# Hybrid decoder block on eight cores: activations with channels on partitions throughout, and a new order of units

## The diff under test

x and the output are laid out by chunk with channels on partitions (the host rearranges them), so that nothing is transposed. All five norms are computed the same way (the conv part has 512 channels, so its Ln takes a factor 2, and its squares pass through ybf instead of the two sq buffers): ScalarE squares a tile of 128 channels by 512 tokens to bf16, TensorE multiplies it by a 128 x 128 matrix of 1/1024 and adds up in a bank, and ScalarE's Ln and Exp make of it a full 128x512 tile of rsqrt, the same on all partitions. VectorE applies it together with the norm's weight (hnA, hnB, fin). Both parts of y are scaled so ahead of w_out (ysC, ysR), so that w_out needs one bank and one add where it had two. x has three chunk buffers in place of two and the separate xin. y of the recurrent part is written over gl. The order of units and all planned times are new, and chunk 0 is planned without the MLP's units.

```diff
-SEQ20 = [("xr", 0)]
-for _t in range(1, 8):
-    SEQ20.append(("xr", _t))
-    SEQ20 += [("gc", _t // 2), ("v", _t // 2)] if _t % 2 else [("gb", _t // 2 - 1)]
-SEQ20.append(("gb", 3))
+NXH, NACC, NTI, NSQ, NRT = 2, 3, 2, 2, 2
+CONV12 = [(kind, i) for i in range(3) for kind in ("gc", "v", "gb")]
+CONV12[8:] = [("gc", 3), ("gb", 2), ("v", 3), ("gb", 3)]
+SEQ20 = [u for t in range(8) for u in (("xr", t), CONV12[t])] + CONV12[8:]
...
-    for t in range(8):
-        conv = [u for u in SEQ20 if u in ((("gc", t // 2), ("v", t // 2)) if t % 2 else (("gb", t // 2 - 1),))]
-        lead = 1 if t == 5 else 3
-        total = 4 if t % 2 else 5
-        out += [("xr", t)] + [W] * lead + conv + [W] * (total - lead)
-    out += [W] * 4 + [("gb", 3)] + [W] * 4
-    for i in range(8):
-        out.append(("wo", i))
-        if i < 4:
-            out.append(("trA", i))
-        out.append(W)
-    out += [W] * 4
+    for t in range(7):
+        n = {1: 3, 4: 4}.get(t, 2)
+        out += [("xr", t)] + n * W + [CONV12[t]] + (5 - n) * W
+    out += [("xr", 7)] + W + [CONV12[7]] + W + [CONV12[8]] + W + CONV12[9:11] + 2 * W + CONV12[11:] + 8 * W
     for j in range(8):
-        if j < 4:
-            out.append(("trB", j))
-        out += [("gel", j), W]
-    assert out.count(W) == 64
-    n = 0
-    units = []
+        out += [("wo", j)] + W * (j < 4)
+    out += 4 * W
+    for j in range(8):
+        out += [("gel", j)] + W
+    assert out.count(W[0]) == 64
...
+            elif kind == "xr":
+                put(end - 1.0, "pre", c, i)
+                put(end + 0.2, "xh", c, i)
+                put(end + 1.2, "his", c, i)
+                put(end + 1.6, "taps", c, i)
+                put(end + 4.6, "xrb", c, i)
+                put(end + 7.6, "bd", c, i)
+                u = end + 8.1
+                put(u + 0.2, "exp1", c, i)
+                put(u + 1.5, "ln1", c, i)
+                put(u + 2.8, "exp2", c, i)
+                put(u + 4.9, "ln2", c, i)
+                put(u + 5.6, "st1", c, i)
+                put(u + 6.6, "exp3", c, i)
+                put(u + 7.4, "st2", c, i)
+                put(u + 9.6, "hst", c, i)
+                put(u + 9.8, "y", c, i)
+                put(u + 11.3, "sqR", c, i)
+                put(u + 13.8, "ssR", c, i)
+                if i == 7:
+                    put(u + 14.2, "rsR", c, 0)
+                    for j in range(8):
+                        put(u + 15.8 + 0.8 * j, "ysR", c, j)
...
-        X = [[sb(f"x{b}_{m}", [128, D], F32) for m in range(4)] for b in range(2)]
-        xin = [sb(f"xin{i}", [128, D], F32) for i in range(2)]
+        X = [sb(f"x{b}", [128, 8, T], F32) for b in range(3)]
...
+                def add_square(bank, kind, c, i):
+                    n = SQ_NO[kind, c, i]
+                    e.wait_ge(a_sq, n + 1)
+                    e.matmul(bank[:], lhsT=mean1024[:], rhs=sq[n % NSQ][:], start=(i == 0), stop=(i == 7)).then_inc(p_ss, 1)
...
                         for k in range(12):
+                            if i == 0 and k == 0:
+                                e.wait_ge(v_ysC, 4 * c + 4)
+                            elif i == 0 and k >= 4:
+                                e.wait_ge(v_ysR, 8 * c + k - 3)
                             slot = (10 * c + 7 + k // 4) % NMIX
                             wv = mring[slot][:].rearrange("p (k c) -> p k c", k=4)
-                            bank = banks[pa if k < 4 else pa + 1]
-                            mm = e.matmul(bank[:], lhsT=ybf[:, k, m * 128:(m + 1) * 128], rhs=wv[:, k % 4, n * 512:(n + 1) * 512],
-                                          start=k in (0, 4), stop=k in (3, 11))
+                            mm = e.matmul(banks[i % 2][:], lhsT=wv[:, k % 4, i * 128:(i + 1) * 128], rhs=ybf[:, k, :], start=(k == 0), stop=(k == 11))
                         mm.then_inc(p_wo, 1)
                     elif kind == "W":
...
+                def square(kind, c, i, src):
+                    n = SQ_NO[SQUARES[kind], c, i]
+                    if n >= NSQ:
+                        e.wait_ge(p_ss, n + 1 - NSQ)
+                    act(sq[n % NSQ][:], src, AF.Square).then_inc(a_sq, 1)
+                def rsqrt(rs, bank, done, c, scale=1.0):
+                    act(rs[:], bank[:], AF.Ln, bias=EPS, scale=scale).then_inc(done, 1)
+                    e.wait_ge(done, 2 * c + 1)
+                    act(rs[:], rs[:], AF.Exp, scale=-0.5).then_inc(done, 1)
...
-                    elif kind == "tap12":
...
-                            act(ysq[k % NYSQ][:], y, AF.Square).then_inc(a_ysq, 1)
-                            act(ybf[:, i, :], y, AF.Copy, scale=pv[:, PV_GR + j:PV_GR + j + 1]).then_inc(a_ybf, 1)
...
-                        stt(hn[i % 2][:], xin[i % 2][:], rsA[:, i:i + 1], gbc[0][:], ALU.mult, ALU.mult).then_inc(v_hnA, 1)
+                        stt(hTa[:, i, :], xs, pv[:, PV_GMIX + i:PV_GMIX + i + 1], rsA[:], ALU.mult, ALU.mult).then_inc(v_hnA, 1)
...
+                    elif kind == "ysR":
+                        e.wait_ge(a_rsR, 2 * c + 2)
+                        if c > 0 and i == 0:
+                            e.wait_ge(p_wo, 8 * c)
+                        stt(ybf[:, 4 + i, :], gl[:, i, :], pv[:, PV_GR + i:PV_GR + i + 1], rsR[:], ALU.mult, ALU.mult).then_inc(v_ysR, 1)
                     elif kind == "cv":
-                        stt(xs, banks[pa][:], rsAB[:, m:m + 1], xs, ALU.mult, ALU.add).then_inc(v_wo, 1)
-                        stt(xs, banks[pa + 1][:], rsAB[:, 4 + m:5 + m], xs, ALU.mult, ALU.add).then_inc(v_wo, 1)
+                        e.tensor_tensor(out=xs, in0=banks[i % 2][:], in1=xs, op=ALU.add).then_inc(v_wo, 1)
...
-                        e.tensor_tensor(out=ti_t[i % NTI][:], in0=acc_t[J % NACC][:], in1=gl[:, i, :], op=ALU.mult).then_inc(g_y, 1)
+                        e.tensor_tensor(out=gl[:, i, :], in0=acc_t[J % NACC][:], in1=gl[:, i, :], op=ALU.mult).then_inc(g_y, 1)
```

More of the change, by code:

```diff
@@ L40 @@
 PV_GR = 80
-NPV = 88
+PV_GMIX = 88
+PV_GMLP = 96
+PV_GFIN = 104
+NPV = 112
 NBLK = 26
@@ new lines, in gelu_unit @@
+    def gelu_unit(end, c, i):
+        put(end - COST["gel"], "gel", c, i)
+        put(end + 0.2, "gelu", c, i)
+        if i % 4 == 3:
+            put(end + 0.1, "ldM", c, i // 4)
+    for m in range(4):
+        put(-1.0, "ldX", 0, m)
+    for k in range(8):
+        put(0.8 * k, "sqA", 0, k)
+        put(0.8 * k + 2.5, "ssA", 0, k)
+        put(9.5 + 0.8 * k, "hnA", 0, k)
+        gelu_unit(18.0 + 1.8 * k, 0, k)
+    put(9.0, "rsA", 0, 0)
+    for n in range(NMIX):
+        put(10.0 + n, "keepM", 0, n)
@@ new lines, in program_order @@
+    for n in (3, 4):
+        put(40.0 + n, "keepM", 0, n)
+    base = 35.0
+    for c in range(NC + 1):
+        s = c - 1
+        at = {}
+        now = base
+        for kind, i in pe_units(c):
+            now += COST[kind]
+            if c == 0 and kind == "xr":
+                now += 5.5
+            elif c == 0 and kind == "wo" and i == 0:
+                now = at["xr", 7] + 36.0
+            at[kind, i] = now
+        length = now - base
+        for (kind, i), end in at.items():
+            if kind in POS_KINDS and kind != "gel":
+                put(end - COST[kind], kind, c, i)
+                pos = POS[kind, i]
+                if pos % 4 == 3:
+                    put(end + 0.1, "ldM", c, pos // 4)
+                    if c == 0:
+                        put(end + 9.0, "keepM", 0, pos // 4 + NMIX)
@@ L105, in program_order @@
             if kind == "W":
[L106 to L109, removed]
+                put(end - COST["W"], "W", s, i)
                 if i % 16 < 8:
-                    put(base, end + 0.2, "relu", s, i)
-                    put(base, end + 1.1, "z", s, i)
-                else:
[L114 to L125, removed]
+                    put(end + 0.2, "relu", s, i)
+                    put(end + 1.1, "z", s, i)
+                else:
+                    put(end + 0.2, "add", s, i)
@@ L126, in program_order @@
+                if i >= 56:
+                    put(end + 1.1, "sqF", s, i - 56)
+                    put(end + 3.6, "ssF", s, i - 56)
                 if i % 16 in MLP_NEXT:
-                    put(base, end + 0.1, "ldW", s, i)
+                    put(end + 0.1, "ldW", s, i)
                     for k in MLP_NEXT[i % 16]:
@@ L130, in program_order @@
                         if s == 0 and n < 16:
[L131 to L203, removed]
@@ new lines, in program_order @@
+                            put(end + 9.0, "keepW", 0, n)
+            elif kind == "gel":
+                gelu_unit(end, c + 1, i)
+            elif kind == "xr":
[21 more added lines that the diff above has]
+                        put(u + 15.8 + 0.8 * j, "ysR", c, j)
+                    if c + 1 < NC:
+                        for k in range(8):
+                            put(end + 10.0 + 1.7 * k, "sqA", c + 1, k)
+                            put(end + 12.5 + 1.7 * k, "ssA", c + 1, k)
+                        put(end + 26.0, "rsA", c + 1, 0)
```

(166 more changed lines are left out.)

344 lines of the change are left out of this document (88 added, 256 removed).

## What the kernel has to compute

```python
def rmsnorm(x, g):
    return x * rsqrt(mean(x * x, axis=-1) + EPS) * g

h = rmsnorm(x, norm_mix_g)
gate_b, gate_c, v, x_r, g = split(h @ w_in, [512, 1024, 1536, 2560])   # 3584 columns
y_conv = gate_b * causal_dwconv(gate_c * v, conv_w)                     # 3 taps
xr = causal_dwconv(x_r, rnn_conv_w) + rnn_conv_b                        # 4 taps
y_rnn = rg_lru(xr, w_a, b_a, w_x, b_x, lam) * gelu(g)   # block-diagonal gates, scan over tokens
y = concat([rmsnorm(y_conv, g_norm_conv), rmsnorm(y_rnn, g_norm_rnn)])
x = x + y @ w_out
h = rmsnorm(x, norm_mlp_g)
x = x + square(relu(h @ W1)) @ W2                                       # 1024 -> 4096 -> 1024
out = rmsnorm(x, final_norm_g)
```

## Baseline

| what | value |
|---|---|
| median of 3 runs | 1948.28 us (1943.24 to 1948.59) |
| profiled execution, its own time | 1938.16 us |
| its span, slowest core | 1936.3 us (cores 1921.6 to 1936.3) |
| PE busy | 1597.5 us (83%) |
| ACT, DVE, POOL busy | 981.6, 874.2, 454.4 us |
| 968 to 1210 us: PE, ACT, DVE busy, granted clock | 216.41, 132.75, 121.47 us, 0.94 |
| 145.2 to 193.6 us: PE, ACT, DVE busy, granted clock | 21.58, 28.12, 24.30 us, 0.74 |
| one unit of 8 matmuls of 512 columns in the chain, at full clock | 1.73 us |
| transposes (L425), thin sums (L499) | 42.0 us of 512, 23.3 us of 384 |
| ACT, mean of one: square of y; square of x (x1024); eviction of a transposed tile | 629; 1053; 1024 ns |
| DVE, mean of one: scaled add of w_out's bank; add of the MLP's bank | 750; 688 ns |

### Profiler output for the unedited kernel

How to read it: one execution, slowest core, us unless ns; L and a number is a source line. 1 busy time by engine, 2 the same in 40 slices (tenths; PEclk the granted TensorE clock), 3 DMA queues, 4 the chain that set the end, 5 groups by cost and what they waited for, 6 DMA issues and landing times.

```text
span 1936.3 us, 26081 instructions; the slowest of 8 cores (1921.6 to 1936.3 us)
## 1 busy us (share of the span) xinstructions
PE 1597.5 (83%) x7528; PEld 713.9 (37%) x7680; DVE 874.2 (45%) x1047; ACT 981.6 (51%) x1747; POOL 454.4 (23%) x613
## 2 busy tenths in 40 slices
PE   0654388879888998889988898889988898889997
PEld 0221133334333443334433443334433343334443
DVE  1145225544455535554355534554355544564413
ACT  1465346634566545654566545663566545662312
POOL 0011012321233113321122212330223212321331
PEclk9877689989999998999999998999999999999999
DMA  7834945786543335343543345332552446332442
GB/s 157 246 87 109 205 151 138 207 224 179 184 170 120 130 147 213 131 153 124 203 153 109 131 174 204 139 127 99 209 190 101 152 158 215 120 118 94 168 174 87
DMA packets 48378, 300.06 MB, mean 155 GB/s; under 512 B 5488, under 2 KB 5488, under 8 KB 18160
## 3 DMA queue, kind: packets, MB, share of 16 engines
q1 hardware_dynamic: 44496, 271.12, 38.4%
q0 software_dynamic: 3744, 27.26, 8.6%
HBM read 281.59 MB, written 44.04 MB: 168 GB/s over the span
## 4 chain that ended last, share of the span: by engine, by line
PE 44%; ACT 16%; DVE 15%; issue 13%; DMA 6%; POOL 4%; DVEq 1%; ACTq 1%; POOLq 0%; SPq 0%
PE bank L553 13%; PE bank L541 11%; PE bank L475 10%; PE bank L519 7%; DVE s_acc L722 6%; ACT s_tr L560 6%; POOL s_ti L903 4%; DVE s_acc L773 3%; DVE s_ti L769 2%; ACT s_ybf L560 2%; ACT s_acc L560 2%; DMA s_mring<-ws 2%; DMA s_gl<-bd 2%; PE bank L425 2%; ACT s_a L560 1%
## 5 line engine op out<-in xcount | busy, mean ns | idle before, releaser
L541 PE MATMUL bank<-s_hTb,s_fring 128*128 128x512 bf16 x2003 | 476.0, 391 | 2.9 <-issue 0.5
L553 PE MATMUL bank<-s_fring,s_z 128*128 128x512 bf16 x1997 | 467.3, 381 | 8.2 <-issue 2.6
L475 PE MATMUL bank<-s_hTa,s_mring 128*128 128x512 bf16 x1750 | 446.7, 401 | 10.7 <-DMA s_mring<-ws 6.0
L917 POOL TENSOR_TENSOR s_z<-s_rt 128x512 bf16<-128x512 f32 x256 | 303.9, 1190 | 538.8 <-ACT s_rt L560 538.3
L838 DVE TENSOR_TENSOR s_x<-bank,s_x 128x512 f32<-128x512 f32 x256 | 174.9, 688 | 394.5 <-PE bank L553 394.5
L541 PEld LDWEIGHTS bank<-s_hTb,s_fring 128*128 128x128 bf16 x2048 | 204.8, 100 | 255.8 <-issue 32.3
L553 PEld LDWEIGHTS bank<-s_fring,s_z 128*128 128x128 bf16 x2048 | 196.4, 98 | 230.2 <-issue 13.6
L560 ACT ACTIVATE s_rt<-bank 128x512 f32<-128x512 f32 x256 | 151.0, 593 | 237.4 <-PE bank L541 228.0
L475 PEld LDWEIGHTS bank<-s_hTa,s_mring 128*128 128x128 bf16 x1792 | 180.0, 102 | 233.7 <-issue 54.1
L722 DVE SCALAR_TENSOR_TENSOR s_acc<-s_xh,s_pv,s_acc 128x512 f32<-128x512 f32 x192 | 169.0, 880 | 135.9 <-ACT s_acc L560 121.0
L519 PE MATMUL bank<-s_mring,s_ybf 128*128 128x512 bf16 x754 | 181.6, 390 | 17.3 <-DMA s_mring<-wf 9.1
(11 more groups left out here) (68 smaller groups left out, 1299.2 us busy)
## 6 DMA issues: line engine op xcount, KB each, us to landing
s_fring<-ws SPq DMA_DIRECT2D x112, 1024.0 KB, 6.4
s_mring<-ws SPq DMA_DIRECT2D x70, 1024.0 KB, 6.2
s_xin<-x SPq DMA_DIRECT2D x32, 512.0 KB, 5.7
s_x<-x SPq DMA_DIRECT2D x32, 512.0 KB, 7.4
s_fring<-wf POOLq DMA_DIRECT2D x16, 1024.0 KB, 13.9
ws<-s_fring SPq DMA_DIRECT2D x16, 1024.0 KB, 9.7
y<-s_x SPq DMA_DIRECT2D x32, 512.0 KB, 5.4
s_mring<-wf POOLq DMA_DIRECT2D x10, 1024.0 KB, 11.4
```

Source lines behind the costliest of these rows:

```text
L475: mm = e.matmul(banks[pos % 2][:], lhsT=wv[:, k, k0:k0 + 128], rhs=hTa[:, k, :], start=(k == 0), stop=(k == 7))
L541: mm = e.matmul(bank[:], lhsT=wv[:, k, f0:f0 + 128], rhs=hTb[:, k, :], start=(k == 0), stop=(k == 7))
L553: mm = e.matmul(bank[:], lhsT=zb[:, f, m * 128:(m + 1) * 128], rhs=wv[:, f % 4, n * 512:(n + 1) * 512], start=(f == 0), stop=(f == 7))
L917: e.tensor_tensor(out=zb[:, i % 8, :], in0=rt[n % NRT][:], in1=rt[n % NRT][:], op=ALU.mult).then_inc(g_z, 1)
```

## A guess before measuring

The prediction took TensorE, starved by the recurrent chain, as the bound: 1948 less 91 (chunks) less 60 (start) plus 5 (tail) gives about 1802 us, 1735 to 1880 in 8 of 10 cases; faster 0.93.

## Measured

The kernel now needs 5.1% less time.

| | before | after |
|---|---|---|
| median, us | 1948.28 | 1846.66 (1846.07 to 1851.13) |
| ratio | 1 | 0.9485, 95% interval 0.945 to 0.9519 |
| span of the profiled execution's slowest core, us | 1936.3 | 1844.5 |
| first unit of w_out starts, us | 205.3 | 164.5 |
| first MLP unit starts, us | 277.9 | 225.9 |

The changed kernel is 101.6 us faster.

The account below looks back on a forecast made before the run.

Parts of the forecast that it names:

- TensorE sets the end but waits for the recurrent chain: Chunks of 512 tokens, 219.7 us each: TensorE waits about 20 us a chunk for squares of y and bf16 branch input.
- TensorE's own work the same, ScalarE 10 us lighter, VectorE 4 heavier: Work per chunk: TensorE swaps 65.3 us for 62 us, ScalarE loses about 10 us net, VectorE gains about 4 us.
- the terms that the forecast listed: ScalarE per chunk: 12 copies (0.7 us), 8 evictions (1.02) go; twelve 1.05 us squares become 24 of 0.63; Ln/Exp adds 6.5.
- The start, 60 us: First chunk: xr units at about 10 us save 30 us, the xin wait 21.1, earlier gelu units perhaps 9.
- the first gelu unit started 6 us sooner in place of 9: Start: gelu units begin perhaps 9 us sooner, their input needing no transposes and waiting only for the bd load.
- The wait for xin: First chunk: the 21.1 us wait for the input xin goes, because x is loaded early.
- 13 us less a chunk, because the block-diagonal matmuls stand 1.6 us later: Recurrent chain: matmuls 1.6 us later behind xr, sums 0.9 us later behind squares, cover most waits; 13 us less a chunk.
- The tail, 5 us longer: After the last unit: squares, sums and eight multiplies make the end about 5 us longer.
- 91 in seven chunks: Steady part: the expected saving of 13 us a chunk, counted seven times, 91 us.
- The feared way to slower, two square buffers binding TensorE and ScalarE: Each of 32 sums a chunk waits about 0.8 us more, 25 us a chunk, giving 2070 us; slower overall 0.05.

## Looking back

### Why the prediction was right in its direction and partly wrong in its reasons

The main cause is twofold. The spans of the two profiled executions differ by 91.8 us. The first chunk brings 52.0 of them: the first MLP unit starts at 225.9 us in place of 277.9, and most of that is the plan of the first chunk, which no longer leaves room for MLP units that are absent there. The later chunks bring 41.2, in six chunks of 6.9 us, and the tail costs 1.3. The later gain comes from the new layout: run with the old order of units and the old times, it took 13.0 us off each chunk. The recurrent chain's new times and a lower clock took almost half of that back. The other 10 of the 101.6 us are no stage's: the earlier kernel's median was 1948 us, but its profiled execution took 1938.

**What bounds the kernel.** The forecast said that TensorE sets the end but waits for the recurrent chain. This holds: in six chunks its waits for squares of y and the bf16 branch input fell from 124 to 21 us, and its idle time from 24.3 to 14.2 us a chunk. A chunk took 221.3 us as a mean of six before the change, where the forecast read 219.7 from three.

**TensorE's own work the same, ScalarE 10 us lighter, VectorE 4 heavier.** Right in direction: TensorE was busy for 197.0 us a chunk before and 196.5 in the repeat of the changed kernel, and VectorE's work rose by 3.8 us (109.6 to 113.4). ScalarE's fell by 13.5 us (121.9 to 108.4), a third more than forecast; the terms that the forecast listed add up to 7.6 less, not to 10.

**The start, 60 us.** The first MLP unit came 52 us earlier. An xr unit took 9.5 us in place of 14.1, and the first gelu unit started 6 us sooner in place of 9. The plan is the larger part: the kernel before with nothing but its first chunk's times planned without MLP units started w_out 27 us earlier and took 1919 us beside 1941, and the changed kernel with its first chunk planned at the old distance started w_out at 195.6 us in place of about 165 and took 1861 us beside 1828 (in different sessions). The later times in the chain helped here alone: with the old ones the first w_out started at 175.6 us. The wait for xin went as foretold, but a wait of 12.3 us for weights took part of its place. The forecast had no term for it. Its source is in the chain of waits: a load of MLP weights, issued by GpSimd, runs from 147.9 to 195.0 us, and the reload of w_in's weights stands behind it in SyncE's fixed list. Loads are issued in the planned order too; with the first chunk planned at the old distance this one started at 180.5 us.

**13 us less a chunk, because the block-diagonal matmuls stand 1.6 us later.** This is the step that failed. The changed kernel gained 6.9 us a chunk, 9.9 in its repeat; that 13 is what the layout gives without the later times is luck. With the old order of units and the old times in the new layout a chunk took 208.3 us, 13.0 less than before, and the kernel took about 1808 us. Over six chunks the later times are a loss: in the kernel before, alone, they made the chunk 6.4 us longer and the kernel 1.8% slower; undone in the changed kernel alone, they brought the chunk from 211.4 to 208.1 us (1815 us). Engines work through one fixed list each, so a later place for one step pushes the next: in the kernel before TensorE waited less for the input (52.7 us became 28.9 in six chunks) and longer for the squares (71.0 became 109.0).

**What the forecast did not see: z.** z is the MLP's squared activation, which the second product of the MLP takes in. In the changed kernel the ninth MLP unit has one mixer unit in front of it, and its last z comes late. TensorE, GpSimd and VectorE around one such place (start us, us, engine line operation, idle before):

```profile
1110.16 1.67 PE L521 MATMUL bank<-s_z,s_fring 128*128 128x512 bf16 x7
1116.41 0.38 PE L521 MATMUL bank<-s_z,s_fring 128*128 128x512 bf16 x1 [4.58 <-POOL s_z L827]
```

```profile
1113.70 0.19 POOL L809 COPY s_hstate<-s_acc 128x1 f32<-128x1 f32 x1 [3.60 <-DVE s_acc L706]
1113.88 1.26 POOL L813 TENSOR_TENSOR s_gl<-s_acc,s_gl 128x512 f32<-128x512 f32 x1
1115.08 0.19 POOL L819 COPY s_cvh<-s_histA 128x2 f32<-128x2 f32 x1
1115.22 1.04 POOL L827 TENSOR_TENSOR s_z<-s_rt 128x512 bf16<-128x512 f32 x1
```

```profile
1107.63 3.88 DVE L663 SCALAR_TENSOR_TENSOR s_acc<-s_xh,s_pv,s_acc 128x512 f32<-128x512 f32 x3
1112.29 1.28 DVE L706 TENSOR_TENSOR_SCAN s_acc<-s_a,s_hstate,s_ti 128x512 f32<-128x512 f32 x1 [0.17 <-DVE s_ti L702]
```

GpSimd has the chain's state copy and y ahead of the last z in its list, and waits 3.6 us for the scan. The eighth matmul of the unit waits 4.58 us. One wait of 3.5 to 4.9 us of this kind stands in each of the six chunks; all waits for z are 44 us together, 7.4 a chunk. They shrank to 16.5 us with the chain's old times, and to 4.4 us with the old order as well. Spreading the final norm's multiplies, which VectorE does in a block of 7 us shortly before, did not change them (51 us; 1837 us). Which of the two, the one unit of distance or GpSimd's order, would be enough to mend alone was not tried.

**What in the layout brings the 13.0 us.** A chunk can be cut at the recurrent chain. The rows are sums over six stretches, each from where ScalarE takes out a chunk's first xr unit to where it takes out the eighth: the kernel before (core 0, 510.5 to 618.7 us and the five like it), the layout with the old order and times (core 5), and the same (core 3) with one scaled copy of each recurrent tile put back on ScalarE.

```profile
sum 653.60, PE 546.67 PEld 235.61 DVE 375.95 ACT 416.69 POOL 204.03; mean PE 91.11 PEld 39.27 DVE 62.66 ACT 69.45 POOL 34.01
```

```profile
sum 608.80, PE 551.91 PEld 241.37 DVE 388.09 ACT 393.38 POOL 207.88; mean PE 91.99 PEld 40.23 DVE 64.68 ACT 65.56 POOL 34.65
```

```profile
sum 631.50, PE 556.27 PEld 241.56 DVE 387.01 ACT 415.89 POOL 207.65; mean PE 92.71 PEld 40.26 DVE 64.50 ACT 69.31 POOL 34.61
```

These stretches became 44.8 us shorter, 7.5 a chunk, with 3.9 us a chunk less of ScalarE's work. The copies put 3.8 us of work a chunk back into them and made them 3.8 us longer. So about half of the 7.5 us is ScalarE's lighter load, at the rate of the copies; what brought the other half, which is mostly a shorter wait for the branch input (52.7 us to 19.6 in six chunks, 24.6 with the copies), was not run apart. The remaining 5.5 us a chunk lie around w_out and the gelu units, where the kernel before transposes: TensorE is busy for 2.7 us less there and idle for 2.8 less. That is also where 9.9 of the 13.7 us lie that this layout takes off ScalarE, so the whole 13.7 must not be priced at the rate of the copies.

**Why ScalarE's load counts at 48% busy.** Over a whole chunk the copies, 5.7 us of ScalarE's work, took 4.2 us, and 1.7% more in all. The Trainium skill's page "Trainium Architecture — The Big Picture", section "The five engines, in one table", lists simple arithmetic as what ScalarE is not for, as VectorE is faster at it. For these tiles the trace does not bear this out: the scaled copy took 0.71 us on ScalarE, and VectorE's multiply of the same tile by two factors into bf16 0.74 us (medians). So what the move gained was not a cheaper operation but one fewer in the engine that the chain goes through.

**The tail, 5 us longer.** It is 1.3 us longer (11.2 to 12.5).

**The sum.** The forecast took 60 us off at the start and 91 in seven chunks, and added 5 for the tail: 1802 us. The profiles have 52, 41 and 1.3. The start is thus 8 us short and the steady part 50: 37 because six chunks gained 6.9 us each and not 13, and 13 because the parts ahead of them and behind them, counted as a seventh chunk, gained nothing. The tail gives 4 back, and 10 come from the high median of the kernel before, which leads to 1846.7 us within rounding. Of the 6.2 us missing a chunk about 3.1 are the chain's new times with the new order (211.4 against 208.3), the other 3.1 the lower granted clock of cores 4 to 7 in the first runs, which three of the four runs of the repeat (median 1828 us) did not show. The feared way to slower, two square buffers binding TensorE and ScalarE, did not come: waits for squares are 8.4 us in six chunks.

### What to carry to other kernels

An engine at half load can still set the pace if it lies in a chain between others: count its operations inside the chain, where each us of ScalarE's work put back cost 0.74 us here, and not those where the waiting engine is busy anyway. Where each engine works through one fixed list, planning a consumer later can move the wait to the next link; judge such a change by the sum of all waits and by the longest of them, and keep the layout and the order apart when timing. A first pass that lacks part of the work deserves a plan of its own, and this can be had without any other change.

### What the runs showed of the hardware

TensorE's mean granted clock did not follow the sum of its idle time alone. The layout with the copies put back was idle for 16.8 us a chunk with no wait over 2.4 us, at 0.99; the changed kernel was idle for 14.9 us with waits of up to 5.0 us, at 0.98. The kernel before with the later times had the most idle time (25.4 us a chunk) and the lowest clock, 0.95. Behind the wait of 4.9 us at 901.89 us in the changed kernel a unit of eight took 3.04 us, where one takes 1.89 in the same view a little later (L455 at 906.17 us). The granted clock was 0.59 from 903.07 to 905.95 us, so most of that stretch was at the lower of the two levels, and 1.00 from 906.2 us.

```profile
901.89 0.53 PE L521 MATMUL bank<-s_z,s_fring 128*128 128x512 bf16 x1 [4.94 <-POOL s_z L827]
903.07 3.04 PE L521 MATMUL bank<-s_z,s_fring 128*128 128x512 bf16 x8
906.17 1.89 PE L455 MATMUL bank<-s_hTa,s_mring 128*128 128x512 bf16 x8
```

VectorE's three taps at 1107.63 us took 3.88 us, and GpSimd ran two z products of 1.07 and 1.04 us in that time (from 1107.55 and 1109.07 us). Three taps without a GpSimd product beside them took 2.46 us, as from 69.03 us, where each took 0.75. The Trainium skill's page "SBUF — State Buffer", section "Terms", says that the two engines arbitrate for a shared port pair, held for a whole instruction, and that the loser is blocked. These rows agree with it: the two taps that met a product took 1.53 and 1.39 us, the third 0.75.
